# X in the chunk's own first steps, state products behind the memory's scores, the second gate in the last step

### What is the reference?

```python
acs = jnp.cumsum(dt * A, axis=2)
seg = acs[:, :, :, None] - acs[:, :, None, :]
decay = jnp.exp(jnp.where(tril, seg, -jnp.inf))          # "seg" products on X, then exp into E
cb = jnp.einsum('bcign,bcjgn->bcijg', Cm, Bm)            # "cb"
y_diag = jnp.einsum('bcijgr,bcjgrp->bcigrp', cb[..., None] * decay, xdt)      # "y"
states = jnp.einsum('bcjgn,bcjgrp->bcgrpn', Bm, xdt * decay_end[..., None])   # "st"
S_next = dA[..., None, None] * S + st                    # decay ("mul"), then add
y_off = jnp.einsum('bcign,bcgrpn->bcigrp', Cm, S_prev) * jnp.exp(acs)[..., None]   # "off"
...
y = y_f + y_b + d_skip[:, None] * xs
yg = y * jax.nn.silu(z_ssd)                              # "gate"
```

### What does the change do?

X of a chunk is built in its own s0 and s1 instead of in s4, s5, s7 and s9 of the chunk before. TensorE's two state products stand at the end of s4 and no longer in s9, and in the rotation they stand between the memory's scores and the memory's values. VectorE's decay of S stands in s4 (before: s6), its adding of the new state at the head of s5 (before: s9). The gate of the second group stands in s9 (before: s8). The load of the chunk after next waits for the last off product instead of the last state product. The plan still has its stage x0, for TensorE's waits alone.

```diff
--- before.py
+++ after.py
@@ -542,9 +542,9 @@
         turn = 0
         for ob_, (si_, ch_) in enumerate(CH):
             kbs_ = keys_of(si_, ch_)
-            uses_ = [("cb",)] + [("s", 0, kb) for kb in kbs_[:2]] + [("s", 0, kb) for kb in kbs_[2:]] + [("s", 1, kb) for kb in kbs_]
-            uses_ += [("seg", hq) for hq in range(4)] + [("pv", 0), ("pv", 1), ("ms", 0), ("ms", 1), ("mpv", 0), ("mpv", 1)]
-            uses_ += [("y", 0), ("off", 0, 0), ("off", 0, 1), ("y", 1), ("off", 1, 0), ("off", 1, 1), ("st", 0), ("st", 1)]
+            uses_ = [("cb",)] + [("s", g, kb) for g in range(2) for kb in kbs_]
+            uses_ += [("seg", hq) for hq in range(4)] + [("pv", 0), ("pv", 1), ("ms", 0), ("ms", 1), ("st", 0), ("st", 1), ("mpv", 0), ("mpv", 1)]
+            uses_ += [("y", 0), ("off", 0, 0), ("off", 0, 1), ("y", 1), ("off", 1, 0), ("off", 1, 1)]
             for use_ in uses_:
                 acc_of[(ob_,) + use_] = turn % 4
                 turn += 1
@@ -1118,7 +1118,7 @@
         def sp_rec(e, ob):
             if ob < len(CH):
                 if ob >= 2:
-                    e.wait_ge(*p_st.at(ob - 2, 1))
+                    e.wait_ge(*p_off.at(ob - 2, 1, 1))
                     e.wait_ge(*A[acc_of[ob - 2, "off", 1, 1]].at("off", ob - 2, 1, 1))
                     if not opening(ob - 2):
                         e.wait_ge(*v_S.at("mul", ob - 2))
@@ -1338,6 +1338,7 @@
                 pe_pv(e, ob, 1)
                 pe_ms(e, ob, 0)
                 pe_ms(e, ob, 1)
+                pe_state(e, ob)
             elif step == "s5":
                 pe_mpv(e, ob, 0)
                 pe_mpv(e, ob, 1)
@@ -1350,8 +1351,6 @@
             elif step == "s8":
                 pe_off(e, ob, 1, 0)
                 pe_off(e, ob, 1, 1)
-            elif step == "s9":
-                pe_state(e, ob)
             elif step == "otr":
                 pe_otr(e, ob)
 
@@ -1566,8 +1565,6 @@
                 e.tensor_copy(out=qT[:, ob % 8, :] if kind == "q" else mqT[:, ob % 6, :], in_=psum).then_inc(*Tb("ntr", u))
 
         def dve_X(e, ob, d, half):
-            if ob >= len(CH):
-                return
             e.wait_ge(*d_ck[ob % 2].at(ob))
             if ob:
                 e.wait_ge(*(p_y.at(ob - 1, 1) if d else p_seg.at(ob - 1, 3)))
@@ -1641,6 +1638,27 @@
                 e.wait_ge(*a_o.at(ob - 1))
             e.tensor_tensor(out=yg[:, gs_], in0=yo[:], in1=zs[:, ob % 6, gs_], op=ALU.mult).then_inc(*v_y("g", ob, g))
 
+        def dve_decay(e, ob):
+
+            if not opening(ob):
+                e.wait_ge(*a_Sbf.at(ob - 1))
+                e.tensor_tensor(out=heads64(S[:]), in0=heads64(S[:]), in1=bc(recf(ob)[:, 64:80], [128, 16, 64], 2), op=ALU.mult).then_inc(*v_S("mul", ob))
+
+        def dve_state(e, ob):
+
+            if not opening(ob):
+                e.wait_ge(*v_S.at("mul", ob))
+            elif ob:
+                e.wait_ge(*acc(ob - 1, "st", 1)[0].at("S", ob - 1, 1))
+            for g in range(2):
+                Ab, psum = acc(ob, "st", g)
+                gs_ = slice(g * 512, (g + 1) * 512)
+                e.wait_ge(*p_st.at(ob, g))
+                if opening(ob):
+                    e.tensor_copy(out=S[:, gs_], in_=psum[:]).then_inc(*Ab("S", ob, g))
+                else:
+                    e.tensor_tensor(out=S[:, gs_], in0=S[:, gs_], in1=psum[:], op=ALU.add).then_inc(*Ab("S", ob, g))
+
         def dve_step(e, step, ob):
             if step == "s0":
                 Ab, psum = acc(ob, "cb")
@@ -1654,6 +1672,11 @@
                     e.wait_ge(*v_M.at(ob - 1, 3))
                 e.tensor_tensor(out=CBm[:, 0, :, :], in0=cbp, in1=bc(Tf_b, [128, 2, 128], 1), op=ALU.mult)
                 e.tensor_tensor(out=CBm[:, 1, :, :], in0=cbp, in1=bc(Tb_b, [128, 2, 128], 1), op=ALU.mult).then_inc(*Ab("CB", ob))
+                dve_X(e, ob, 0, 0)
+                dve_X(e, ob, 1, 0)
+            elif step == "s1":
+                dve_X(e, ob, 0, 1)
+                dve_X(e, ob, 1, 1)
             elif step == "s2":
                 dve_M(e, ob, 0)
                 dve_M(e, ob, 1)
@@ -1663,40 +1686,23 @@
                 dve_pv(e, ob, 0)
             elif step == "s4":
                 dve_pv(e, ob, 1)
-                dve_X(e, ob + 1, 0, 0)
+                dve_decay(e, ob)
             elif step == "s5":
+                dve_state(e, ob)
                 dve_mpv(e, ob, 0)
                 dve_mpv(e, ob, 1)
-                dve_X(e, ob + 1, 0, 1)
             elif step == "s6":
                 dve_off(e, ob, 0, 0)
                 dve_y(e, ob, 0)
-                if not opening(ob):
-                    e.wait_ge(*a_Sbf.at(ob - 1))
-                    e.tensor_tensor(out=heads64(S[:]), in0=heads64(S[:]), in1=bc(recf(ob)[:, 64:80], [128, 16, 64], 2), op=ALU.mult).then_inc(*v_S("mul", ob))
             elif step == "s7":
                 dve_off(e, ob, 0, 1)
                 dve_gate(e, ob, 0)
-                dve_X(e, ob + 1, 1, 0)
             elif step == "s8":
                 dve_off(e, ob, 1, 0)
                 dve_y(e, ob, 1)
                 dve_off(e, ob, 1, 1)
+            elif step == "s9":
                 dve_gate(e, ob, 1)
-            elif step == "s9":
-                if not opening(ob):
-                    e.wait_ge(*v_S.at("mul", ob))
-                elif ob:
-                    e.wait_ge(*acc(ob - 1, "st", 1)[0].at("S", ob - 1, 1))
-                for g in range(2):
-                    Ab, psum = acc(ob, "st", g)
-                    gs_ = slice(g * 512, (g + 1) * 512)
-                    e.wait_ge(*p_st.at(ob, g))
-                    if opening(ob):
-                        e.tensor_copy(out=S[:, gs_], in_=psum[:]).then_inc(*Ab("S", ob, g))
-                    else:
-                        e.tensor_tensor(out=S[:, gs_], in0=S[:, gs_], in1=psum[:], op=ALU.add).then_inc(*Ab("S", ob, g))
-                dve_X(e, ob + 1, 1, 1)
 
         def dve_sweep_b(e):
             wait_sweep_a(e)
@@ -1715,10 +1721,6 @@
                     dve_scale(e, stage[1])
                 elif stage[0] == "ntr":
                     dve_ntr(e, stage[1])
-                elif stage[0] == "x0":
-                    for d in range(2):
-                        for half in range(2):
-                            dve_X(e, 0, d, half)
                 elif stage[0] in STEPS:
                     dve_step(e, *stage)
```

### What does the profiler show before the change?

How to read it: one execution, slowest core, us unless ns; L and a number is a source line. 1 busy time by engine, 2 the same in 40 slices (tenths; PEclk the granted TensorE clock), 3 DMA queues, 4 the chain that set the end, 5 groups by cost and what they waited for, 6 DMA issues and landing times.

```text
span 3594.8 us, 65809 instructions; the slowest of 8 cores (3575.3 to 3594.8 us)
## 1 busy us (share of the span) xinstructions
PE 3238.3 (90%) x20658; PEld 1632.5 (45%) x20658; DVE 2016.0 (56%) x3604; ACT 1458.4 (41%) x2211; POOL 490.8 (14%) x983
## 2 busy tenths in 40 slices
PE   3899999999998796198899999999999999999988
PEld 2455555444444353144444445444444445454433
DVE  3255654445556636235666666566665666665663
ACT  3566666565555543213333323332323333232330
POOL 1111111111110100011011111102020211111011
PEclk9999999999999997599999999999999999999989
DMA  6577883444446912533355565747474756646445
GB/s 219 167 230 218 245 242 118 146 158 174 176 154 202 274 49 102 214 129 147 122 195 205 183 221 179 238 170 240 161 222 162 226 186 203 213 170 223 167 161 176
DMA packets 174219, 663.94 MB, mean 185 GB/s; under 512 B 50880, under 2 KB 51392, under 8 KB 123712
## 3 DMA queue, kind: packets, MB, share of 16 engines
q1 hardware_dynamic: 161088, 617.78, 52.2%
q0 software_dynamic: 12800, 41.95, 3.0%
HBM read 507.22 MB, written 152.44 MB: 184 GB/s over the span
## 4 chain that ended last, share of the span: by engine, by line
PE 68%; DVE 11%; DMA 7%; issue 7%; ACT 4%; POOL 1%; SPq 1%; DVEq 1%; ACTq 0%; POOLq 0%
PE psY L1203 33%; PE psA L685 15%; PE psA L697 5%; DVE rec_a L944 3%; DMA bg_in<-w_big 3%; DMA res<-x 2%; PE psA L1230 2%; PE psA L1231 2%; PE psT L670 2%; PE psT L1311 1%; DMA y<-res 1%; PE psT L732 1%; PE psY L707 1%; DVE Sa L966 1%; PE psY L1201 1%
## 5 line engine op out<-in xcount | busy, mean ns | idle before, releaser
L1203 PE MATMUL psY<-wring,hnB 128*128 128x512 bf16 x4096 | 926.5, 380 | 16.4 <-DVE qn L1540 12.1
L685 PE MATMUL psA<-hnT,wf 128*128 128x512 bf16 (+1 forms) x3584 | 820.5, 383 | 14.8 <-ACT u L795 13.4
L1203 PEld LDWEIGHTS psY<-wring,hnB 128*128 128x128 bf16 x4096 | 393.8, 98 | 473.9 <-issue 29.8
L1203 PE MATMUL psY<-wring,oT 128*128 128x512 bf16 x2432 | 559.3, 384 | 6.3 <-DVE qn L1540 4.7
L685 PEld LDWEIGHTS psA<-hnT,wf 128*128 128x128 bf16 x3584 | 350.6, 100 | 422.7 <-issue 47.8
L1203 PEld LDWEIGHTS psY<-wring,oT 128*128 128x128 bf16 x2432 | 236.3, 99 | 284.6 <-issue 25.1
L697 PE MATMUL psA<-u,Dw 128*128 128x512 bf16 x1100 | 278.5, 385 | 5.9 <-ACT cv L804 5.9
L1406 ACT ACTIVATE sq<-psY 128x512 f32<-128x512 f32 x160 | 95.4, 596 | 461.2 <-PE psY L1203 461.2
L1515 DVE TENSOR_TENSOR res<-psY,res 128x512 f32<-128x512 f32 x160 | 110.1, 689 | 266.2 <-PE psY L1203 161.0
L1510 DVE SCALAR_TENSOR_TENSOR zs<-sq,psY 128x512 bf16<-128x512 f32 x160 | 109.9, 687 | 233.1 <-ACT sq L1406 233.0
L795 ACT ACTIVATE u<-psA 128x512 bf16<-128x512 f32 (+1 forms) x224 | 131.7, 588 | 231.2 <-PE psA L685 230.7
(11 more groups left out here) (157 smaller groups left out, 4187.0 us busy)
## 6 DMA issues: line engine op xcount, KB each, us to landing
wring<-wb SPq DMA_DIRECT2D x215, 1024.0 KB, 8.0
xin<-x SPq DMA_DIRECT2D x80, 1024.0 KB, 6.4
rec<-ck_st SPq DMA_DIRECT2D x40, 1472.0 KB, 9.2
bg_in<-w_big SPq DMA_DIRECT2D x100, 512.0 KB, 6.7
ck_st<-rec_a SPq DMA_DIRECT2D x40, 1088.0 KB, 4.4
res<-x SPq DMA_DIRECT2D x160, 256.0 KB, 6.1
y<-res POOLq DMA_DIRECT2D x160, 256.0 KB, 6.9
wb<-bg_out SPq DMA_DIRECT2D x100, 256.0 KB, 5.6
```

What stands on the lines that cost most here:

```text
L685: ins = e.matmul(psA[j % 2][:, 0:n * 128].rearrange("p (s n) -> p s n", n=128), lhsT=wf[:, cb, k, :], rhs=hnT[:, s0:s0 + n, k, :], start=k ...
L1203: ins = e.matmul(psum, lhsT=src[:, k, :], rhs=wring[:, halves[k // 8] % 4, k % 8 * 512:(k % 8 + 1) * 512], start=k == 0, stop=k == KC - 1)
```

### How fast was the old version?

| what | value |
|---|---|
| median of 3 runs | 3621.57 us (3612.67 to 3949.77) |
| the profiled execution | 3596.28 us, span 3594.8 us |
| TensorE (PE), VectorE (DVE), ScalarE (ACT) busy | 90%, 56%, 41% of the span |
| 2300 to 2500 us (middle tiles): PE, DVE, ACT busy | 196.69, 127.59, 65.37 us of 200 |
| 3300 to 3500 us (last tile in it): PE, DVE, ACT busy | 176.09, 129.76, 69.48 us of 200 |
| chain that ended last | PE 68%, DVE 11%, DMA 7%, issue 7%, ACT 4% |

### What did the forecast say?

TensorE was taken as the bound in the second sweep's eight middle tiles. A loss of 50 to 55 us there, less about 10 gained in the first and last tiles, made 40 us slower: 3660 us, range 3618 to 3692.

### Did it help?

Run time went up by 4.4%.

The kernel after is slower: a ratio of 1.0443 to the kernel before, with a 95% interval of 1.0413 to 1.0472. Its runs took 3773.30 to 3780.75 us, those of before 3612.67 and 3621.57 us.

A forecast was written before the change was run, and what follows sets the result against it.

The forecast's parts named there:

- The wait itself: End of s4: the second state product waits for VectorE to empty pv 1, some 2.4 us in a tile's first chunk.
- The term for the middle tiles: Eight middle tiles, second sweep: waits at s4 of some 1.9 us a chunk over 32 chunks, 50 to 55 us lost.
- The part that hides: Middle tiles: a few present waits for qn hide in the new loss, bringing 60 us to 50 to 55.
- The gain of 10 us in the first and last tiles: First and last tiles: vanished waits for off terms, mostly taken back by s4 waits of 2 to 4 us a chunk.
- the two waits it was made of: First and last tiles: off-term waits of 23.1 and 6.8 us go; s4 waits of 2 to 4 us a chunk come.
- X in the chunk's own s0 and s1: In s0 and s1, X is ready one dense unit before the segment products and costs nothing.
- The strongest way to the other side: VectorE's lag at s4 shrinks to 0.5 us: 16 us lost against 30 won, 3607 us; no separate chance given.

### Why was the prediction right in its direction and wrong in its size?

The main cause: TensorE's state products, moved to the end of s4, use the psA banks of pv 0 and pv 1 of the same chunk, and TensorE, which bounds this part, stands still until VectorE has emptied them: 112.4 us in 56 waits. Behind many of these pauses the granted clock falls for some microseconds, which costs tens of microseconds more. Moving only these two products one dense unit later took the loss from 4.43% to 0.88%; a bare wait of TensorE for the emptying of pv 1, with no work moved, put into the kernel before made a loss of 4.32%.

- **The wait itself was foreseen, and is there.** The prediction said that the second state product must wait for the divisions of pv 1, some 2.4 us in the first chunk of a tile. The kernel after shows a pause of 2.70 us there. That dense units cover the engines' lateness elsewhere, and that nothing covers this one, was read rightly from TensorE's 196.69 busy us of 200. The Trainium skill, "Perfetto Trace Analysis", section "Matmuls", says that independent groups of matmuls should rotate through different PSUM banks so that the emptying of one overlaps the matmuls of the next. The trace agrees, and shows how close the reuse may be here: with one dense unit of 3.6 us between, the wait falls to 7.6 us; without it, it is 112.4. The kernel before had that distance: there the memory's values took the bank of pv 0 one dense unit later, and waited for it 3.4 us in all.
- **The term for the middle tiles was too small.** It was sized at 1.9 us a chunk, 60 us over 32 chunks, and 50 to 55 after a part that hides in other waits. The wait measured 87.7 us in the 32 chunks, 2.7 us a chunk. Most of the difference is in a tile's second chunk, sized at 1.3 us, some 10 over eight tiles, where 26.8 were measured: in one such chunk TensorE pauses twice, 0.72 us for pv 0, which the prediction had not priced, and 1.83 us for pv 1, since VectorE adds a dense unit to the result (0.69 us) between the two sets of divisions. The part that hides was sized rightly: TensorE's wait for qn, VectorE's scaling of a unit of queries, fell in the middle tiles from 11.9 to 5.9 us. But waits for CBm, the masked products of C and B (4.6 to 13.7 us), and for kt, the scaling of a unit of keys (none to 8.5 us), grew beside it, and idle time grew by 96 us.
- **The clock had no term at all, and this is the step that failed most.** The sum priced a pause at its own length. The trace shows a pause of 2.12 us after which the next dense unit takes 5.30 us instead of 3.61, and the middle tiles at a granted clock of 0.97 instead of 1.00: 51 us of longer matmuls there, 68 us over the whole second sweep. The bare wait for pv 1 in the kernel before gave the same 5.30 us and the same 0.97; a bare wait of 1 us a chunk left 1.00 and cost 27 us for 32 us of waits. Not all of the 51 us stand behind the waits for pv: at seven tile openings the clock fell behind waits for CBm and kt of 1.1 to 1.8 us. The Trainium skill, "TensorE: Matmul & The Clock Gate", section "A second HAM failure mode: psum-queue depth-cycling", describes TensorE idling between groups of matmuls as it cycles through PSUM queues, with the clock swinging between its two levels. The trace agrees, with the 0.76 and 0.81 of two stretches of 4 us around and behind one pause.
- **The gain of 10 us in the first and last tiles did not come, though the two waits it was made of did what was said.** The state products' waits for y and off there, 32.0 us, vanished, and 24.7 us of waits for pv came in their place, which is a gain of 7. But TensorE got other new waits there: 9.0 us for the exponent of the attention's scores (PT) and 6.9 for the new state, none of which the kernel before had. With the clock at 0.90 against 0.96 in the first tile and 0.88 against 0.90 in the last, the two stages lost 13.8 and 17.7 us.
- **X in the chunk's own s0 and s1 costs next to nothing in all, as was said.** Alone in the kernel before it gave 3604.11 and 3611.71 us, beside 3597.95 to 3612.34. Put back alone in the kernel after it left 3762 and 3764 us. It isn't quite free: TensorE's waits for kt are 10.8 and 11.8 us with X in s0 and s1, and 1.4 without.
- **The strongest way to the other side did not come.** It asked for VectorE to be only 0.5 us late at s4. Most pauses there were 2 to 3 us: VectorE's scaling, reduction or adding of dense units stands ahead of the divisions, whatever the late steps hold.

So the middle tiles, which were to lose 50 to 55 us, lost 96 us of idle time and 51 of slower matmuls, and the other stages lost 31.5 us instead of gaining 10. That is the 179 us between the two profiled executions; the ratio of the timed runs makes it about 160. What makes the 0.88% left when the state products stand one unit later stays open. Two waits of TensorE grew with it. Those for kt, 12.1 us there against 1.4 in the kernel before, come with X in s0 and s1, though X moved alone has 10.8 us of them and lost nothing that could be measured. Those for CBm, 23.1 us against 7.4, do not come with X: they are 26.6 us with X put back and 6.9 with X alone moved. So they come with the rotation, the state's decay or adding, the gate or the later load; which of them wasn't tried.

### What carries over to other kernels?

Before an accumulator's use is moved ahead in a rotation, look up who empties the bank it will get, and when: not how long that emptying takes, but what stands in front of it in that engine's list. On the engine that bounds the kernel, put a piece of independent work of the length of that lateness between the two uses; here one dense unit of 3.6 us was worth 3.5% of the kernel. And don't price a repeated pause of TensorE at its length alone: here lone pauses of 1 us cost what they lasted, those of 2 to 4 us more. Look at the granted clock and at the duration of the unit behind it, and time the suspected wait by itself in the old kernel, which costs one line.

### What did the runs show of the hardware that was not expected?

- The granted clock fell behind pauses of 2 to 3 us between long stretches of dense matmuls, but not behind each: the unit behind a 2.12 us pause took 5.30 us, the one behind another pause of 2.69 us took 3.61, like the one behind a pause of 0.99 us where a short wait was put in alone. Over the middle tiles, 87.7 us of waits for pv in 40 pauses (and some 22 us for CBm and kt) went with 51 us of longer matmuls; 32.2 us in 33 lone pauses over the sweep went with a middle clock of 1.00.
- The granted clock also fell behind shorter pauses close together: waits of 1.22 and 1.12 us, some 2.5 us apart, were followed by 4 us at 0.65, and a unit of 16 matmuls of 256 columns took 3.09 us where it took 1.91 before them.
- Where one pause was followed by the lower clock, 16 matmuls of 512 columns took 1.7 us more, and the clock was back at 1.00 within about 10 us of the pause's end.
